# Feed-forward up units of pairs 3, 5 and 7 by seven half-size products instead of four full ones

**Profiler page.** How to read it: one execution, slowest core, us unless ns; L and a number is a source line. 1 busy time by engine, 2 the same in 40 slices (tenths; PEclk the granted TensorE clock), 3 DMA queues, 4 the chain that set the end, 5 groups by cost and what they waited for, 6 DMA issues and landing times.

```text
span 2020.7 us, 27320 instructions
## 1 busy us (share of the span) xinstructions
PE 2002.4 (99%) x10444; PEld 1669.3 (83%) x10444; DVE 979.5 (48%) x1486; ACT 941.8 (47%) x1607; POOL 1159.5 (57%) x937
## 2 busy tenths in 40 slices
PE   9999999999999999999999999999999999999998
PEld 7888899888877778898888788988897887777787
DVE  3184644542244336554632388777885234442321
ACT  4124443522244446334522387677675235554542
POOL 4445877675533215877765558878886442413342
PEclk9999999999999999999999999999999999999999
DMA  5233333233432212332333434343433331112131
GB/s 172 88 100 101 98 105 105 84 86 101 116 105 84 88 60 84 103 107 85 97 86 101 118 105 128 107 124 105 118 107 89 105 91 63 63 63 84 42 104 63
DMA packets 259569, 193.61 MB, mean 96 GB/s; under 512 B 9555, under 2 KB 247431, under 8 KB 259448
## 3 DMA queue, kind: packets, MB, share of 16 engines
q1 hardware_dynamic: 256188, 190.67, 31.5%
q10 hardware_dynamic: 3260, 1.28, 0.3%
HBM read 189.66 MB, written 2.27 MB: 95 GB/s over the span
## 4 chain that ended last, share of the span: by engine, by line
PE 57%; issue 23%; POOL 15%; ACT 2%; DVE 2%; DMA 1%; POOLq 0%; SPq 0%; ACTq 0%; DVEq 0%
POOL wlo L782 14%; PE bank L2494 12%; PE bank L2495 12%; PE bank L2496 12%; PE bank L2711 5%; PE bank L2712 5%; PE bank L2713 5%; PE bank L3071 1%; PE bank L3067 1%; PE bank L3035 1%; POOL f0aLo L818 1%; DVE xc L2077 1%; DMA rows<-cums 1%; POOL wlo L851 0%; DVE xC L2077 0%
## 5 line engine op out<-in xcount | busy, mean ns | idle before, releaser
L782 POOL TENSOR_TENSOR wlo<-raw,whi 128x512 fp32r<-128x512 f32 (+1 forms) x532 | 669.9, 1290 | 693.4 <-ACT whi L940 678.4
L940 ACT ACTIVATE whi<-raw 128x2048 fp32r<-128x2048 f32 (+1 forms) x131 | 233.0, 1779 | 310.6 <-PE bank L2496 301.8
L2494 PE MATMUL bank<-hHi,whi 128*128 128x512 f32 (+1 forms) x880 | 349.9, 398 | 2.3 <-POOL wlo L782 1.4
L2496 PE MATMUL bank<-hHi,wlo 128*128 128x512 f32 (+1 forms) x880 | 341.5, 388 | 0.0
L2495 PE MATMUL bank<-hLo,whi 128*128 128x512 f32 (+1 forms) x880 | 341.2, 388 | 0.0
L803 POOL TENSOR_TENSOR wlo<-raw,whi 128x512 fp32r<-128x512 f32 x144 | 193.2, 1365 | 81.3 <-ACT whi L1105 81.3
L2494 PE MATMUL bank<-whi,hHi 128*128 128x256 f32 (+1 forms) x640 | 219.3, 343 | 0.4 <-issue 0.3
L2496 PE MATMUL bank<-whi,hLo 128*128 128x256 f32 (+1 forms) x640 | 208.5, 326 | 0.0
L2495 PE MATMUL bank<-wlo,hHi 128*128 128x256 f32 (+1 forms) x640 | 208.3, 325 | 0.0
L2494 PEld LDWEIGHTS bank<-hHi,whi 128*128 128x128 f32 x880 | 165.4, 188 | 42.3 <-issue 5.1
L2496 PEld LDWEIGHTS bank<-hHi,wlo 128*128 128x128 f32 x880 | 165.2, 188 | 34.8
(11 more groups left out here) (458 smaller groups left out, 4143.9 us busy)
## 6 DMA issues: line engine op xcount, KB each, us to landing
raw<-in_ssd_w_in SPq DMA_DIRECT2D x48, 512.0 KB, 4.9
raw<-in_ffn_w_gate SPq DMA_DIRECT2D x44, 512.0 KB, 4.4
raw<-in_ffn_w_up SPq DMA_DIRECT2D x44, 512.0 KB, 4.6
raw<-in_gla_w_in SPq DMA_DIRECT2D x40, 512.0 KB, 4.6
rows<-cums SPq DMA_DIRECT2D x64, 256.0 KB, 5.6
raw<-in_ffn_w_down SPq DMA_DIRECT2D x32, 384.0 KB, 3.6
raw<-in_attn_w_qkv SPq DMA_DIRECT2D x24, 512.0 KB, 4.4
raw<-in_conv_w_in SPq DMA_DIRECT2D x23, 512.0 KB, 4.4
```

Of the source, the lines that this page charges most:

```text
L782: ins = pool.tensor_tensor(wlo[s][:, part], raw[s][:, part], whi[s][:, part].bitcast(F32), ALU.subtract)
L940: act.activation(whi[s][:, 0:w], raw[s][:, 0:w], ACT.Copy).then_inc(w_hi, 1)
L2494: pe.matmul(dst, hi1, hi2, start=first, stop=False)
L2496: return pe.matmul(dst, lo1, hi2, start=False, stop=last)
```

**Timings so far.**

| | before |
|---|---|
| time, median of 3 runs | 2022.56 us |
| the profiled execution's own time | 2022.42 us |
| its span in the profile | 2020.7 us |
| TensorE (PE) busy | 2002.4 us, 99%, 10,444 matmuls |
| weight loads of TensorE (PEld) busy | 1669.3 us, 83% |
| GpSimd (POOL) busy | 1159.5 us, 57% |
| VectorE (DVE) busy | 979.5 us, 48% |
| ScalarE (ACT) busy | 941.8 us, 47% |
| mean granted clock of TensorE | 0.999 |

**Reference program.**

```python
def swiglu(h, w_gate, w_up, w_down):
    return (jax.nn.silu(h @ w_gate) * (h @ w_up)) @ w_down
...
        h = rms_norm(x, ffn_norm[i])
        x = x + swiglu(h, ffn_w_gate[i], ffn_w_up[i], ffn_w_down[i])
```

**Patch.** In pairs 3, 5 and 7 of both layers the up unit is also computed by seven half-size products (quarters v11, S4 of the gate, vS2, vS1, vS3, v12, v22, vS4). A pair of this kind has 14 quarters instead of 11, four weight sums and four block sums more on VectorE, and three more results that ScalarE keeps aside. Two of the new weight sums are put in `t32`; the other two overwrite blocks of `raw[1]`, as those of the gate do in `raw[0]`. VectorE makes the first two up blocks before the last two weight sums of the next pair. As 97 quarters a layer don't fill eight slots evenly, seven slots are skipped over a layer (`SLOT_AT`). Some buffers take other places in the memory.

```diff
 TURNS = ["11", "12", "S2", "S1", "S3", "22", "u0", "S4", "u1", "u2", "u3"]
+BOTH_TURNS = ["11", "12", "S2", "S1", "S3", "22", "v11", "S4", "vS2", "vS1", "vS3", "v12", "v22", "vS4"]
+BOTH = (3, 5, 7)
+SUMMED = SEVENS + len(BOTH)
...
+ORDER = [(_i, _name) for _i in range(FIRST_SEVEN, LAST_SEVEN + 1) for _name in turns(_i)]
+QUARTERS = len(ORDER)
+SKIPPED = -QUARTERS % 8
+SLOT_AT = []
+for _r in range(QUARTERS):
+    SLOT_AT.append(_r + min(SKIPPED, max(0, _r - 8) * (SKIPPED + 1) // (QUARTERS - 16)))
+assert SLOT_AT[-1] % 8 == 7 and SLOT_AT[-8] == SLOT_AT[-1] - 7
...
+def turned_ahead(r):
+
+    return len([at for at in SLOT_AT if at <= SLOT_AT[r] - 8])
...
+                       (f"f{j}room", [P, 3 * 256], F32), (f"f{j}sil", [P, 2 * SEQ], F32)]) for j in range(2)]
...
+                         (f"f{j}plain", [P, FT * SEQ], F32), (f"f{j}upkept", [P, 3 * 256], F32)])
...
+            if name in ("vS1", "vS4"):
+                return v3(t32[int(name == "vS4")][:, :], 4)
...
+                    if s and i in BOTH:
+                        return [late("q_lo", turned_by(j, i, "v22")), late("s_made", 4 * summed_units(j, i, True) + 4)]
...
-                        act.wait_ge(*late("q_mm", QUARTERS * j + r - 7))
+                        act.wait_ge(*late("q_mm", QUARTERS * j + turned_ahead(r)))
...
+                    if n >= 3 and i > BOTH[0]:
+                        k = max(k for k in BOTH if k < i)
+                        act.wait_ge(*late("c_made", 4 * summed_units(j, k, True) + 4))
+                    copy(kept_part(j, i, n), bank[4 if n >= 3 else 0][:, 0:256], L("kept"))
+
+                def both_sevens(i):
+
+                    kept(i, 0, "11")
+                    kept(i, 1, "S2")
+                    turn_high(i, "vS2")
+                    turn_high(i, "vS1")
+                    kept(i, 2, "S3")
+                    for name in ("vS3", "v12", "v22"):
+                        turn_high(i, name)
+                    kept(i, 3, "v11")
+                    turn_high(i, "vS4")
+                    turn_high(i + 1, "11")
+                    kept(i, 4, "vS2")
+                    gate_silu(i, 0, 1)
+                    turn_high(i + 1, "12")
+                    gate_silu(i, 1, 0)
+                    kept(i, 5, "vS3")
+                    for name in turns(i + 1)[2:8]:
+                        turn_high(i + 1, name)
...
+                def first_up_sums(i):
+
+                    n = u_up + 2 * i + 1
+                    dve.wait_ge(raw_full[1], 32 * (n // 2 + 1))
+                    if i > BOTH[0]:
+                        dve.wait_ge(*late("q_lo", turned_by(j, max(k for k in BOTH if k < i), "vS4")))
+                    tt(source(j, i, "vS1"), raw_quarter(1, 1, 0), raw_quarter(1, 1, 1), ALU.add).then_inc(L("s_made"), 1)
+                    tt(source(j, i, "vS3"), raw_quarter(1, 0, 0), raw_quarter(1, 1, 0), ALU.subtract).then_inc(L("s_made"), 1)
+
+                def last_up_sums(i):
+
+                    s0 = 4 * summed_units(j, i, True)
+                    dve.wait_ge(*late("s_made", s0 + 2))
+                    dve.wait_ge(*late("q_lo", turned_by(j, i, "v11")))
+                    tt(source(j, i, "vS2"), source(j, i, "vS1"), raw_quarter(1, 0, 0), ALU.subtract).then_inc(L("s_made"), 1)
+                    dve.wait_ge(*late("s_made", s0 + 3))
+                    tt(source(j, i, "vS4"), raw_quarter(1, 0, 1), source(j, i, "vS2"), ALU.subtract).then_inc(L("s_made"), 1)
+
+                def up_block(i, b, half, kept, src, name):
+
+                    dve.wait_ge(*late("kept", 3 * summed_units(j, i, True) + kept + 1))
+                    dve.wait_ge(*late("q_mm", turned_by(j, i, name)))
+                    to = plain(j, 2 * i + b)[:, 256 * half:256 * half + 256]
+                    tt(to, kept_part(j, i, 3 + kept), src[:, 0:256], ALU.add).then_inc(L("c_made"), 1)
+
+                def up_product(i, b, blocks):
+
+                    dve.wait_ge(*late("c_made", 4 * summed_units(j, i, True) + blocks))
+                    dve.wait_ge(S(f"sil_ready{j}"), 2 * i + (1 - b) + 1 + 1)
+                    chain(tt(plain(j, 2 * i + b), plain(j, 2 * i + b), tile(sil, b), ALU.mult))
+                    tt(plain(j, 2 * i + b), plain(j, 2 * i + b), rstd[:, :], ALU.mult).then_inc(S(f"a_done{j}"), 1)
...
+                def both_sevens(i):
+
+                    first_up_sums(i)
+                    block(i, 0, 0, 0, bank[2], "12")
+                    last_up_sums(i)
+                    block(i, 1, 1, 2, bank[1], "S1")
+                    block(i, 1, 0, 2, bank[3], "22")
+                    first_sums(i + 1)
+                    scaled(i, 1, 3)
+                    block(i, 0, 1, 1, bank[1], "S4")
+                    scaled(i, 0, 4)
+                    up_block(i, 1, 1, 2, bank[5], "vS1")
+                    up_block(i, 0, 0, 0, bank[6], "v12")
+                    last_sums(i + 1)
+                    up_block(i, 1, 0, 2, bank[7], "v22")
+                    up_product(i, 1, 3)
+                    up_block(i, 0, 1, 1, bank[5], "vS4")
+                    up_product(i, 0, 4)
...
+                def up_sevens(i, v):
+
+                    quarter(bank[4], i, "v11", half(0, 0), True, 256)
+                    pe.wait_ge(*late("c_made", 4 * v + 2))
+                    quarter(bank[1], i, "S4", half(1, 1), False, 256)
+                    pe.wait_ge(*late("kept", 3 * v + 4))
+                    quarter(bank[4], i, "vS2", summed(i, 2, 0), False, 256)
+                    pe.wait_ge(S(f"a_done{j}"), 2 * i + 1)
+                    quarter(bank[5], i, "vS1", summed(i, 0, 1), True, 256)
+                    pe.wait_ge(*late("kept", 3 * v + 5))
+                    quarter(bank[4], i, "vS3", summed(i, 1, 2), False, 256)
+                    quarter(bank[6], i, "v12", half(1, 0), True, 256)
+                    quarter(bank[7], i, "v22", summed(i, 3, 3), True, 256)
+                    pe.wait_ge(*late("c_made", 4 * v + 5))
+                    quarter(bank[5], i, "vS4", half(1, 1), False, 256)
...
-                    if again:
+                    if i - 1 in BOTH:
+                        pe.wait_ge(*late("kept", 3 * v))
+                    elif again:
                         pe.wait_ge(S(f"a_done{j}"), 2 * i)
+                    if i in BOTH:
+                        up_sevens(i, v)
+                        return
```

More of the change, by code:

```diff
@@ L141, with turns @@
 TURNS = ["11", "12", "S2", "S1", "S3", "22", "u0", "S4", "u1", "u2", "u3"]
+BOTH_TURNS = ["11", "12", "S2", "S1", "S3", "22", "v11", "S4", "vS2", "vS1", "vS3", "v12", "v22", "vS4"]
+BOTH = (3, 5, 7)
 SEVENS = LAST_SEVEN + 1 - FIRST_SEVEN
+SUMMED = SEVENS + len(BOTH)
 LOW_ON_POOL = [1, 3, 5, 7, 9, 11, 13, 15]
 LOW_ON_DVE = [t for t in range(FT) if t not in LOW_ON_POOL]
-QUARTERS = len(TURNS) * SEVENS
+def turns(i):
+    return BOTH_TURNS if i in BOTH else TURNS
+ORDER = [(_i, _name) for _i in range(FIRST_SEVEN, LAST_SEVEN + 1) for _name in turns(_i)]
[5 more added lines that the diff above has]
+assert SLOT_AT[-1] % 8 == 7 and SLOT_AT[-8] == SLOT_AT[-1] - 7
 def turn_at(i, name):
-    return len(TURNS) * (i - FIRST_SEVEN) + TURNS.index(name)
+    return ORDER.index((i, name))
+def turned_ahead(r):
+    return len([at for at in SLOT_AT if at <= SLOT_AT[r] - 8])
 LATER = {"q_hi": ("x_turn", 8), "q_lo": ("w0_lo", 3), "q_mm": ("y_mixed", 8), "s_made": ("y_hi", 8), "kept": ("x_squared", 8),
@@ L259, in build @@
         m_ffn = [area([(f"f{j}aHi", [P, FT * SEQ], F32R), (f"f{j}aLo", [P, FT * SEQ], F32R),
-                       (f"f{j}sil", [P, 2 * SEQ], F32)]) for j in range(2)]
+                       (f"f{j}room", [P, 3 * 256], F32), (f"f{j}sil", [P, 2 * SEQ], F32)]) for j in range(2)]
         m_seven = [area([(f"f{j}sums", [P, 16 * SEQ], F32R), (f"f{j}wsum", [P, 3 * SEQ], F32), (f"f{j}kept", [P, 3 * SEQ], F32),
-                         (f"f{j}plain", [P, FT * SEQ], F32)]) for j in range(2)]
+                         (f"f{j}plain", [P, FT * SEQ], F32), (f"f{j}upkept", [P, 3 * 256], F32)])
+                   for j in range(2)]
         att_spec = [("qk", [P, 2 * KT * SEQ], F32), ("vtok", R8, F32)]
@@ L265, in build @@
         att_spec += [(f"pT{hh}", [P, 1280], F32) for hh in range(2)] + [(f"G1{hh}", V, F32) for hh in range(2)]
-        att_spec += [("ast", [P, 32], F32), ("spare", [P, 2528], F32)]
+        att_spec += [("ast", [P, 32], F32), ("spare", [P, 2528 + 3 * 256], F32)]
         with scope(att_spec) as m_att:
-            m_toe = area([("rb", [NBUCKETS + 1, HEADS], F32), ("bkt", [NBUCKETS + 1, 640], F32), ("toe", [HEADS, 640], F32)])
             m_att.update(area([("G00", V, F32), ("G01", V, F32)]))
+        m_toe = area([("under", [P, 16384], F32), ("rb", [NBUCKETS + 1, HEADS], F32), ("bkt", [NBUCKETS + 1, 640], F32),
+                      ("toe", [HEADS, 640], F32)])
         m_o = area([("oHi", R8, F32R), ("oLo", R8, F32R)])
@@ L326, in turned_by, with summed_units @@
             return QUARTERS * j + turn_at(i, name) + 1
-        def seven(j, i):
```

(58 more changed lines are left out.)

**Forecast.** The prediction took TensorE to bound the stage: 4.8 us saved by the short products, with nearly no wait from the other engines' extra work, gave 2022.6 - 4.8 = 2017.8 us. It predicted 2017.9 us, between 2016.5 and 2021.5 us.

**Outcome.** The edit hardly moved the run time (+0.19%).

The changed kernel takes 2026.04 us (median of 12 runs, 2025.37 to 2028.73) beside 2022.78 us for the kernel before (12 runs, 2022.38 to 2023.75): a ratio of 1.0019, 95% interval 1.0011 to 1.0027. It is slower by 3.3 us, where 4.8 us less were forecast.

A forecast was written before the change was run, and what follows sets the result against it.

The forecast's parts named there:

- What the short matmuls save: On TensorE, an up unit goes from 10.9 to 10.1 us, 0.8 us less; six units make 4.8 us.
- GpSimd's time: In a changed pair of about 20.2 us, GpSimd's 14 low parts take 20.3 us together, all of its time.
- the pairs between: Pairs between the changed ones have 11 low parts on GpSimd in about 21 us, so nearly no wait was expected.
- the ring: Low parts run ahead of TensorE: that of S2 was begun at 271.89 us, its quarter reached at 280.1 us.
- The estimate for VectorE: Four weight sums more, of at most 1.8 us, bring VectorE to some 17 us a pair.
- The slack: At the next pair's S2, sum, high and low part take about 3 us, and some 2.5 us are left.
- The point of the next sums: Tightest point: the next pair's S2, whose sum on VectorE stands behind the block of v12; some 2.5 us of slack.
- The strongest way to the other side: VectorE and GpSimd stretch each other; TensorE waits 2 us in each changed pair, 2030 us; slower had chance 0.11.

**Why the prediction was wrong.**

**The main cause.** The kernel became slower because the low parts of the weights, made on GpSimd, take longer for a changed pair than TensorE does. From the low part of S2 in pair 5 to that in pair 6 GpSimd needs 23.9 us: 14 low parts in 21.2 us, and two pauses of 1.35 us in which VectorE overwrites the block that was just read and ScalarE makes its high part. TensorE's 14 quarters take 20.2 us. The plain pair between gives back only 1.5 us (19.5 us against 21.0), so two pairs go at 43.4 us where TensorE needs 41.1. With the low parts of the six new quarters cut to a quarter of their length and nothing else changed, every wait in the two stages went and the kernel took 2017.4 us. Per layer the stage is 2.5 us shorter in that kernel than before, and 2.0 us longer in the changed kernel: three units gain 2.5 us, the waits cost 4.5 us.

**What the short matmuls save: held.** 48 matmuls of 512 columns at 0.227 us against 84 of 256 at 0.120 us were to save 0.8 us a unit, 4.8 us in all. In the kernel with short low parts, and in the one with pairs 3 and 7 alone, a unit saved 0.84 us, which makes 5.0 us.

**GpSimd's time: the step that failed.** The prediction took 14 low parts at the mean durations of before, 20.3 us, called that all of the pair's time, and let the pairs between and the ring make up for it. Three things were off. The low parts took 21.2 us, 0.9 us more, as VectorE's added work stretches them. At the worst three in a row (S3, 22 and the quarter behind it) take 5.16 us where they took 3.80 us before; the row of before:

```profile
274.85 3.80 POOL L803 TENSOR_TENSOR wlo<-raw,whi 128x512 fp32r<-128x512 f32 x3
```

The pauses, 2.7 us a round, were not in the sum at all, and are the larger miss. And the plain pair gives back much less than its 11 low parts suggest, as its own round waits for the load and the sums of the next gate unit: GpSimd stood idle for 3.0 us there. The estimate for VectorE, some 17 us a pair, was near: it was busy for 15.9 us in pair 3 and 18.7 us in the longer pair 5.

**The slack: enough for one pair, but far less than 2.5 us.** The prediction found some 2.5 us of slack at the next pair's S2, and expected nearly no wait. (It put the end of v12 three quarters ahead of the pair's end; only v22 and vS4 stand behind v12, and the 2.5 us fit these two and the next pair's 11 and 12.) It followed the sum, the high and the low part of S2, and left out the copy of quarter 11, which ScalarE makes behind all six high parts and TensorE needs before S2. Behind pair 3 that copy was done at 279.70 us, and TensorE went on to S2 at 279.87 us, so 0.17 us were left; the low part, done at 278.21 us, had 1.7 us left (rows of the changed kernel: the copy; S2 on TensorE):

```profile
279.33 0.37 ACT L990 ACTIVATE f0kept<-bank 128x256 f32<-128x256 f32 x1
```

```profile
279.87 0.28 PE L2821 MATMUL bank<-f0sums,whi 128*128 128x256 f32 x1
```

The lead of the ring did not last either. In the trace the low part of S2 was begun 7.3 us before TensorE reached that quarter in pair 3, 3.0 us in pair 4 and 4.4 us in pair 5. So behind pair 3 there was no wait; from that shorter lead the round of pair 5 ended in a wait of 1.6 us, and pair 7 did the same. With pair 5 put back to the old form, and the ring running no further ahead, pair 7 had its full lead of 8.2 us and no wait, and the kernel took 2019.0 us, faster than before by 3.5 us.

**The point of the next sums: the place was right, the releaser was not.** The prediction saw the last weight sums of the next pair as the tightest point, but behind the up block of v12. They waited 0.80 us longer than that, for the low part of quarter 11, whose block the sum overwrites. With this sum put in another buffer and made ahead of the block, the kernel took 2022.4 us, 3.7 us less than the changed one, as long as the kernel before; the two edits were not tried apart. With the sums merely put ahead of both up blocks it took 2032.1 us: they began no earlier, and TensorE waited up to 2.5 us for the block.

**The strongest way to the other side** was named: VectorE and GpSimd stretch each other, the low parts fall behind, TensorE waits 2 us behind each changed pair. That is what happened in four pairs of six, at 2.3 us each (9.1 us in all by the stage times), where the prediction's 12 us had it in all six; slower was given a chance of 0.11.

**What is not the main cause.** The profile puts TensorE's wait down to ScalarE's copy of quarter 11, which stands behind six high parts. With the copy moved to behind the first of them the kernel took 2026.8 us: TensorE then waited for low parts and block sums instead, and the stages took as long. So the copy sets where the wait falls, and not how much is lost. Late gate loads are a lesser part: with the gate units loaded only in part, the kernel took 2023.7 us, 2.3 us less than the changed one, and the waits behind the changed pairs stayed, at 1.3 us.

What stays open is how the stretched low parts and the two pauses share the loss. At 1.29 us each 14 low parts would be 18.1 us, with the pauses 20.8 us, against 20.2 us on TensorE, and the plain pair gives back 1.5 us; so by this estimate taking away the stretching or the pauses might do. No kernel without the stretching was tried.

**What to carry to other kernels.**

For a change that splits work into more, smaller pieces, sum the round of every helper engine from one piece to the same piece of the next turn, with its pauses, and compare that with the new time of the bound engine, not the busy time with the old. A slack read from one turn is a store that several turns draw on: ask how much a turn takes from it and how much the turns between give back. And a wait that a profile puts down to a copy in a fixed order may be only the last link; moving the copy shows it. A slack, in turn, is measured to the last thing that the bound engine waits for, in every engine's fixed order: here, behind the first changed pair, the low part had 1.7 us left where the copy had 0.17 us.

**What the runs showed of the hardware.**

A two-input operation of VectorE with both inputs in SBUF and one of GpSimd lengthen each other when they overlap. The same sum of VectorE for S2 took 1.70 us beside a low part (at 317.86 us of the changed kernel), and this with GpSimd idle:

```profile
294.93 0.69 DVE L1963 TENSOR_TENSOR raw<-f0wsum,raw 128x512 f32<-128x512 f32 x1
```

A low part takes 1.29 us alone and some 1.72 us beside such operations; where both engines have a row of them they go in step, each at one in about 1.7 us, which is less than the 1.98 us of one of each alone (0.69 and 1.29), while a block sum of VectorE that reads one input from PSUM keeps its 0.41 us. The Trainium skill, "SBUF — State Buffer", section "Who interferes with whom", says that a VectorE instruction with two SBUF inputs contends with a GpSimd instruction that reads SBUF, and that one with at most one SBUF input, outside the 2-port modes, does not. These rows agree with both: 1.70 us against 0.69 us with two SBUF inputs, and 0.41 us kept with one.

A matmul of 256 columns costs 0.120 us back to back and one of 512 columns 0.227 us, at a granted clock of 0.999 (2.4 GHz): halving the columns left 53% of the cost. The Trainium skill, "TensorE: Matmul & The Clock Gate", section "Wait — 56ns, not 53.3ns?", gives the columns divided by 2.4 GHz and about 2.5 ns; that would be 0.109 and 0.216 us here, and a saving of 1.2 us a unit by this estimate. The measurement, 0.84 us, decides.
